# Gate chunks of the first feed-forward: one product of 512 columns for both parts of the activations, the middle tap on ScalarE

**Profile.** How to read it: one execution, slowest core, us unless ns; L and a number is a source line. 1 busy time by engine, 2 the same in 40 slices (tenths; PEclk the granted TensorE clock), 3 DMA queues, 4 the chain that set the end, 5 groups by cost and what they waited for, 6 DMA issues and landing times.

```text
span 1015.3 us, 17802 instructions
## 1 busy us (share of the span) xinstructions
PE 977.7 (96%) x6995; PEld 909.0 (90%) x6995; DVE 816.8 (80%) x1224; ACT 514.6 (51%) x625; POOL 5.1 (1%) x7
## 2 busy tenths in 40 slices
PE   6999969999999999999999998999999999999998
PEld 6999847899999999999999998988889998888886
DVE  5797984799989888799989897888984858855655
ACT  3888265543343445744444445656556465444442
POOL 1000000000000000000000000000000000000000
PEclk9999998999999999999999999999999999999999
DMA  8753321477877766479998985554332557765551
GB/s 242 230 178 125 125 83 45 166 235 238 270 249 247 242 213 224 150 234 313 340 314 297 315 267 125 167 166 125 126 121 97 165 166 241 249 205 174 198 165 42
DMA packets 163163, 199.88 MB, mean 197 GB/s; under 512 B 13232, under 2 KB 138154, under 8 KB 163114
## 3 DMA queue, kind: packets, MB, share of 16 engines
q1 hardware_dynamic: 163114, 199.20, 60.4%
HBM read 198.13 MB, written 1.05 MB: 196 GB/s over the span
## 4 chain that ended last, share of the span: by engine, by line
PE 67%; DVE 19%; ACT 5%; issue 4%; DMA 3%; SPq 0%; DVEq 0%; ACTq 0%
PE psX L1809 11%; PE psX L1844 11%; PE psX L1804 5%; PE psX L1805 5%; DVE wlo L988 4%; PE psA L1804 3%; PE psA L1809 3%; PE psA L1805 3%; ACT whi L505 2%; DMA raw<-in_w_in 2%; PE psX L1814 2%; PE psX L1874 2%; PE psA L1821 2%; PE psX L1815 2%; PE psX L1816 2%
## 5 line engine op out<-in xcount | busy, mean ns | idle before, releaser
L988 DVE TENSOR_TENSOR wlo<-raw,whi 128x2048 fp32r<-128x2048 f32 x151 | 345.2, 2288 | 77.5 <-ACT whi L505 77.1
L505 ACT CAST whi<-raw 128x2048 fp32r<-128x2048 f32 x150 | 286.5, 1912 | 168.2 <-PE psA L1809 66.7
L1804 PE MATMUL psX<-hboth,whi 128*128 128x256 f32 x720 | 175.9, 285 | 0.0
L1805 PE MATMUL psX<-hboth,whi 128*128 128x256 f32 x720 | 174.7, 283 | 0.0
L1809 PE MATMUL psX<-hboth,wlo 128*128 128x256 f32 x1200 | 156.0, 283 | 0.0
L1809 PEld LDWEIGHTS psX<-hboth,wlo 128*128 128x128 f32 x1200 | 151.2, 192 | 2.3
L1804 PEld LDWEIGHTS psX<-hboth,whi 128*128 128x128 f32 x720 | 138.2, 192 | 0.9 <-DVE scr L1546 0.6
L1805 PEld LDWEIGHTS psX<-hboth,whi 128*128 128x128 f32 x720 | 138.2, 192 | 0.3 <-issue 0.2
L1844 PE MATMUL psX<-hboth,whi 128*128 128x512 f32 x480 | 114.4, 391 | 0.0
L1368 DVE SCALAR_TENSOR_TENSOR adacc<-scr,small,adacc 128x256 f32<-128x256 f32 (+1 forms) x175 | 105.4, 602 | 6.2 <-DMA scr<-in_ada_w 0.3
L1844 PEld LDWEIGHTS psX<-hboth,whi 128*128 128x128 f32 x480 | 88.8, 188 | 17.7
(11 more groups left out here) (367 smaller groups left out, 1735.0 us busy)
## 6 DMA issues: line engine op xcount, KB each, us to landing
raw<-in_ffn_w SPq DMA_DIRECT2D x66, 1024.0 KB, 5.3
scr<-in_ada_w SPq DMA_DIRECT2D x36, 1024.0 KB, 7.4
raw<-in_w_in SPq DMA_DIRECT2D x33, 1024.0 KB, 5.6
raw<-in_w_ffn_gate SPq DMA_DIRECT2D x11, 1024.0 KB, 5.4
raw<-in_w_ffn_up SPq DMA_DIRECT2D x11, 1024.0 KB, 5.7
raw<-in_w_ffn_down SPq DMA_DIRECT2D x11, 1024.0 KB, 5.0
raw<-in_w_out SPq DMA_DIRECT2D x8, 1024.0 KB, 5.2
raw<-in_w_ple_gate SPq DMA_DIRECT2D x4, 1024.0 KB, 5.5
```

Source lines behind the costliest of these rows:

```text
L505: a_.copy(whi[b % 3][:, :], raw[b % 3][:, :]).then_inc(sem("hi_ready"), 1)
L988: v_.tensor_tensor(wlo[b % 3][:, :], raw[b % 3][:, :], whi[b % 3][:, :].bitcast(F32), ALU.subtract).then_inc(sem("lo_ready"), 1)
L1804: pe.matmul(dst, wh, xh, start=start, stop=False, skip_group_check=True)
L1805: pe.matmul(dst, wh, xl, start=False, stop=False, skip_group_check=True)
```

**Old kernel.**

| | us |
|---|---|
| median of 3 runs | 1014.82 (1013.05 to 1015.17) |
| the profiled execution | 1017.08 |
| its span, first to last instruction | 1015.3 |
| TensorE busy in the span | 977.7 (96%) |
| VectorE busy | 816.8 (80%) |
| ScalarE busy | 514.6 (51%) |

**Task.**

```python
def conv_glu(h, w_gate, w_up, conv_w, conv_b, w_down):
    S = h.shape[1]
    a = h @ w_gate
    u = h @ w_up
    pad = CONV_WIDTH // 2
    ap = jnp.pad(a, ((0, 0), (pad, pad), (0, 0)))
    c = conv_b
    for j in range(CONV_WIDTH):
        c = c + ap[:, j:j + S] * conv_w[j]
    return (jax.nn.gelu(c, approximate=False) * u) @ w_down
```

**Change tried.** The gate chunks of the first feed-forward (units 1 to 10) take the wide form. The convolution then reads the sum `f_sum` instead of PSUM, and its first instruction (middle tap and bias) moves to ScalarE as `middle_tap`, an activation with the tap as scale and the bias as bias, once for each half. On VectorE the convolution is moved behind the `lo` of the next gate chunk. Unit 0 keeps its old form. TensorE waits for GELU of unit i instead of its convolution ahead of a gate product.

```diff
@@ -205,7 +205,7 @@
         accv = psA[:, :, :].rearrange("p a (b c) -> p (a b) c", b=2)
         wide = psX[:, :, :].rearrange("p (n t) (x s) -> p n t x s", n=2, x=2)
         GATE, UP = 0, 1
-        is_wide = [(0, 1, 1), (0, 0, 1)]
+        is_wide = [(1, 1, 1), (0, 0, 1)]
 
         def sums(f, n):
             return sum(FSTEP - 1 for g in range(f) if is_wide[n][g])
@@ -744,6 +744,14 @@
                         act.wait_ge(sem("wt_used"), b + 3 * i)
                     a_.activation(f_g, f_t if f == 0 else f_sum if is_wide[GATE][f] else psX[:, 0, :].rearrange("p (a s) -> p a s", a=2), ACT.Gelu if f == 0 else ACT.Silu).then_inc(sem("ge_ready"), 1)
 
+                def middle_tap(i):
+
+                    act.wait_ge(sem("gate_sum"), sums(f, GATE) + i + 1)
+                    for t in range(2):
+                        at = [22 * j + 2 + t for j in (1, 3)]
+                        tap, bias = (colsA[:, 2 * i + a:2 * i + a + 1] if isinstance(i, int) else colsA[:, bass.ds(2 * i + a, 1)] for a in at)
+                        a_.activation(f_t[:, t, :], f_sum[:, t, :], ACT.Identity, bias=bias, scale=tap).then_inc(sem("tap_ready"), 1)
+
                 def low_part(i, n, dst, done):
 
                     act.wait_ge(sem("wt_used"), b + 3 * i + (4 if n == UP else 3))
@@ -759,6 +767,8 @@
                         low_part(i, GATE, f_low, "gate_low")
                     hi(b + 5, i)
                     act.wait_ge(sem("actf_ready"), FSTEP * f + i + 1)
+                    if f == 0:
+                        middle_tap(i)
                     gate(i + 1)
                     if is_wide[UP][f]:
                         low_part(i, UP, f_up, "up_low")
@@ -1347,7 +1357,10 @@
                             return colsA[:, 22 * j + 2 * (i + first) + t:22 * j + 2 * (i + first) + t + 1]
                         return colsA[:, bass.ds(2 * i + (22 * j + 2 * first + t), 1)]
                     ft = f_t[:, t, :]
-                    link(v_.tensor_scalar(ft, gatep[:, t, :], tap(1), tap(3), ALU.mult, ALU.add))
+                    if first:
+                        dve.wait_ge(sem("tap_ready"), 2 * i + t + 1)
+                    else:
+                        link(v_.tensor_scalar(ft, gatep[:, t, :], tap(1), tap(3), ALU.mult, ALU.add))
                     link(v_.scalar_tensor_tensor(ft[:, 1:S], gatep[:, t, 0:S - 1], tap(0), ft[:, 1:S], ALU.mult, ALU.add))
                     ins = v_.scalar_tensor_tensor(ft[:, 0:S - 1], gatep[:, t, 1:S], tap(2), ft[:, 0:S - 1], ALU.mult, ALU.add)
                 ins.then_inc(sem("conv_ready"), 1)
@@ -1409,9 +1422,9 @@
                 last = isinstance(i, int) and i == FSTEP - 2
                 if is_wide[GATE][f]:
                     gate_sum(f, i)
+                lo(b + 5, i)
                 if f == 0:
                     conv(f, b + 2, i, 1)
-                lo(b + 5, i)
                 piece(f, i, 0)
                 hidden(f, b + 3, i, 1)
                 if last:
@@ -1457,7 +1470,7 @@
                 peel = (1, 0, ADA_TAIL - 1)[f]
                 for i in range(peel):
                     step(f, b, i)
-                links = [12, 7, 0][f]
+                links = [10, 7, 0][f]
                 chain[0] -= links * peel
                 start = chain[0]
                 chain[1] = links
```

Besides, four semaphores of the kernel's beginning become two that count on: `gain_set` and `cols_ready` are `columns_set` (1, 2), `gam_ready` and `reduced` are `gamma_then_angles` (1, 2). Two of their waits:

```diff
-            act.wait_ge(sem("gam_ready"), 1)
+            act.wait_ge(sem("gamma_then_angles"), 1)
...
-            pe.wait_ge(sem("gain_set"), 1)
+            pe.wait_ge(sem("columns_set"), 1)
```

More of the change, by code:

```diff
@@ L554, in _ @@
             hi(0)
-            act.wait_ge(sem("gain_set"), 1)
+            act.wait_ge(sem("columns_set"), 1)
             for k in range(4, KT):
@@ L634, in _ @@
                     a_.activation(condT, colB("c", 0, 8), ACT.Silu).then_inc(sem("cond_ready"), 1)
-                    act.wait_ge(sem("reduced"), 1)
+                    act.wait_ge(sem("gamma_then_angles"), 2)
                     a_.activation(trig[:, :, 1, :], red, ACT.Sin).then_inc(sem("act_set"), 1)
@@ L1034, in _ @@
             dve.wait_ge(sem("gain_tr"), 1)
-            v_.tensor_copy(gain0[:, :], psW[:, 0, 0:8]).then_inc(sem("gain_set"), 1)
+            v_.tensor_copy(gain0[:, :], psW[:, 0, 0:8]).then_inc(sem("columns_set"), 1)
             for t in range(TT):
@@ L1038, in _ @@
                 v_.tensor_scalar(xn[:, t, :], xtok[:, t, :], row_rs[:, t:t + 1], None, ALU.mult).then_inc(sem("xn_ready"), 1)
-            dve.wait_ge(sem("gain_set"), 1)
+            dve.wait_ge(sem("columns_set"), 1)
             for k in range(4):
@@ L1051, in _ @@
             v_.tensor_copy(colsA[:, :], psS[:, 0:NROW_A])
-            v_.tensor_copy(colsB[:, :], psS[:, P:P + NROW_B]).then_inc(sem("cols_ready"), 1)
-            dve.wait_ge(sem("cols_ready"), 1)
+            v_.tensor_copy(colsB[:, :], psS[:, P:P + NROW_B]).then_inc(sem("columns_set"), 1)
+            dve.wait_ge(sem("columns_set"), 2)
             v_.tensor_scalar(subg, colA("subln"), 1.0 - LAMBDA_INIT, None, ALU.mult)
@@ L1060, in _ @@
             v_.tensor_tensor(ge[:, :, 0, :], gm[:, :, 0, :], mx, ALU.subtract)
-            v_.tensor_tensor(ge[:, :, 1, :], gm[:, :, 1, :], mx, ALU.subtract).then_inc(sem("gam_ready"), 1)
+            v_.tensor_tensor(ge[:, :, 1, :], gm[:, :, 1, :], mx, ALU.subtract).then_inc(sem("gamma_then_angles"), 1)
             v_.tensor_scalar(foxg_q, colB("foxg"), 0.125, None, ALU.mult)
@@ L1095, in angles @@
                     link(v_.scalar_tensor_tensor(red, kr, -c3, red, ALU.mult, ALU.add))
-                    v_.tensor_scalar(red, red, 3.1415925, -3.1415925, ALU.min, ALU.max).then_inc(sem("reduced"), 1)
+                    v_.tensor_scalar(red, red, 3.1415925, -3.1415925, ALU.min, ALU.max).then_inc(sem("gamma_then_angles"), 1)
             Ef, Eb = E[:, 0:4], E[:, 4:8]
```

**Forecast.** TensorE was taken as the limit, VectorE close behind; the new order makes VectorE's cycle 17.46 us against TensorE's 17.10. Over the loop this shifts the end by 6.6 us, 1014.82 to 1021.4, range 1017 to 1024.5.

**After the run.** New time over old: 1.0088, so slower.

The changed kernel takes 1024.3 us (median of 5 runs, 1022.96 to 1027.52) against 1015.17 for the kernel before in the same session (5 runs, 1013.05 to 1016.44): a ratio of 1.0088, 95% interval 1.0074 to 1.0103. It is slower, and a little more so than the forecast of 1021.4, inside the range of 1017.0 to 1024.5. The profiled execution took 1022.96 with a span of 1021.1; the one of before had 1017.08 and 1015.3.

A forecast was written before the change was run, and what follows sets the result against it.

The forecast's parts named there:

- What bounds the kernel: First feed-forward: TensorE limits at 17.28 us a step; VectorE's free cycle is 16.29, so it has 1 us of slack.
- Part 1: Gate products: 16 of 512 columns replace 32 of 256, gaining 0.18 us per chunk, 1.8 together if TensorE stays the limit.
- Part 2: VectorE's work per step: shorter convolution plus gate_sum, falling by 0.79 us.
- Part 3: Convolution behind the split: GELU and the up chunk's cast lose their cover; VectorE's cycle becomes 17.46 us, 1.17 longer.
- What hides the taps: Middle taps on ScalarE, about 0.55 us each, end before the convolution and cost nothing; without the split ahead, 0.6 to 1.3.
- The sum: First step 17.10 us, then seven cycles of 17.46; last split at 370.18, a shift of 6.6 us.
- this choice between 6.6 and 5.0: Last modulation load: 6.6 us shift if it takes as long as before, 5.0 if the median 7.4 us; 6.6 taken.
- some extra waits: Allowance between the forecast of 1021.4 and the range's upper end of 1024.5 us.
- rival 2: Loop: the gate load, issued sooner, overlaps the modulation load, which becomes the wait; 1025.4 us; chance 0.07.
- rival 1: Loop: TensorE stays the limit, faster, with VectorE's cycle under 17.10 us; result 1013.0; chance 0.11.
- Rival 3: Less than the sum: last load is quick and some step is held by TensorE; 1017 to 1020 us; chance 0.12.
- Rival 4: No change: earlier waits at the end (1.59 us for the load, 0.77 for the fold) hide the loss; chance 0.04.

The follow-up runs named there:

- e7: Kernel before with only the middle taps moved to ScalarE, narrow gate, convolution ahead of the split: 1016.61 us, ratio 1.0004.
- e3: Changed kernel with ScalarE's cast of the next up chunk put ahead of GELU in the first feed-forward: 1015.94 us, ratio 0.9995.
- e2: Changed kernel with the convolution put back ahead of the split of the next gate chunk: 1013.83 us, ratio 0.9972 to the kernel before.
- e1: Kernel before, narrow and with all taps on VectorE, with only the split put ahead of the convolution: 1029.93 us, ratio 1.0124.
- e9: Changed kernel with 16 products of zeros in TensorE's idle stretch ahead of the fold: 1022.35 us, ratio 1.0055 to the kernel before.
- e10: Changed kernel as it is, run beside e9 on the same chip: 1024.13 us, ratio 1.0078 to the kernel before.
- e8: As e2, with the fold after output tile 5 of the first feed-forward's last down product: 1013.81 us, ratio 0.9975 to the kernel before.
- e4: Changed kernel with the convolution ahead of the split and all three taps on VectorE: 1020.65 us, ratio 1.0040 to the kernel before.
- e5: Changed kernel itself, run again on another chip: 1025.26 us, ratio 1.0089 to the kernel before.
- e6: Changed kernel with the fold after output tile 5 instead of 2 of the first feed-forward's last down product: 1024.69 us, ratio 1.0082.
- e12: The kernel of e4 without fillers, run beside e11: 1020.14 us, ratio 1.0033 to the kernel before.
- e11: The kernel of e4 with 16 products of zeros ahead of the fold: 1017.81 us, ratio 1.0012 to the kernel before.

**Why the prediction was right, point by point.**

**What bounds the kernel.** The reading held: with VectorE 1 us short of TensorE's pace, latency decides. e7 shows the slack directly.

**Part 1, the wide product.** 16 of them take 3.82 us in the trace after as in the earlier trace rows, so 0.229 us from start to start. It is worth nothing in the changed kernel, as said. That TensorE's step is 17.10 us can be seen in e3, where TensorE is the limit: 17.09. The rule of the Trainium skill that was weighed there (TensorE: Matmul & The Clock Gate, Back-to-back issue gap) would by an estimate have saved 0.04 us a step and not 0.18, so 17.24 us; the trace agrees with the row and not with the rule. TensorE stood 0.3 us a step ahead of the down product, where 0.36 was forecast.

**Part 2, VectorE's work.** The last instruction of the convolution starts 289.76 - 288.10 = 1.66 us behind the first, as worked out (0.63 + 0.40 + 0.63); in e2, where the split stands right behind it, the whole of it takes 302.29 - 300.22 = 2.07 us, where 2.06 was forecast for the old 3.45. As a busy time it is a gain, but it is the smaller part of VectorE's fall in the window: by the shares of the two windows VectorE is busy about 15.2 us of a cycle before and 14.7 after, and 1.81 us of waits have come in.

**Part 3, the order.** This was the cause. From gate_sum, forecast and measured (285.30 = 0): split 0.60 and 0.60, convolution 2.80 and 2.80, GELU 4.98 and 4.98, hidden 5.64 and 5.65, cast 5.52 and 5.52, split of the up chunk 7.47 and 7.44, piece 9.68 and 9.65, split of the down chunk 14.66 and 14.62, next gate_sum 17.46 and 17.42. e1 makes the same two waits by the order alone, and e2 removes them by the order alone.

**What hides the taps.** The two took 1.10 us together, 0.55 each as taken, and were over before the convolution. The other half of that sentence was tested by e2: without the split ahead of them VectorE waits 1.05 us a step for them, within the 0.6 to 1.3 given.

**The sum.** The first step took 233.02 - 215.96 = 17.06 us, where 17.10 was taken. The last split of the loop came at 369.61 (forecast 370.18), the piece at 381.51 (381.99), the additions at 386.36 (386.8). In this trace the first gate_sum already starts 0.24 us earlier than the convolution of before; from there the additions are 6.37 us late, where 6.6 was forecast. The last modulation load was as late as before (1.57 against 1.59), so it moved with the split, and this choice between 6.6 and 5.0 was right. Two details of the end were off and cost nothing: TensorE's last down product started 2.8 us later (377.29 before, 380.09 after), not 3 to 4, and three output tiles stand ahead of the fold, not two.

**What the sum left out.** The slower products behind TensorE's wait at the end. The prediction says that the last down product moves by 3 to 4 us and then waits for the fold in any case, and counts that as free. The wait was indeed free for the work that follows it; but it grew from 0.77 to 4.03 us, the clock fell in it, and the products behind it, which the additions wait for, took 1.8 times as long: 1.8 us by e9 and e10. The Trainium skill (TensorE: Matmul & The Clock Gate, What's actually happening) says that an idle stretch throttles TensorE to half its clock and that activity releases it. These traces agree (0.52 and 0.63 of the clock behind the 4.03 us), though behind a shorter stretch, as told below, only most of them do. I had not drawn on it. With the idle stretch filled, the changed kernel is 1022.35 - 1016.61 = 5.7 us slower than before (ratio interval: 4.1 to 7.1), and its stage takes 175.69 - 169.34 = 6.35 us more in the trace, where the steps of the sum gave 6.6. Without the filling it is 7.5 to 9.1 us slower in the three sessions. The other steps of the sum held to within 0.6 us.

**What stays open.** In the two traces of the changed kernel from the sessions with 9.1 us the stage took only 7.4 us more than before. So some 1.7 us of these medians lie elsewhere. One place where executions differ can be seen: behind the second feed-forward TensorE stands 2.17 us idle (2.16 in some) for the high part of the next activations, ahead of 621.38 in the trace of before and of 628.76 in that of the changed kernel. Behind it the granted clock is 0.50 before (window 622 to 624) and 1.00 after (630 to 632). The same wait was followed by the low clock in ten of the fourteen traces, and not in those of the changed kernel (twice), e2 and e8. From the last reduction of the second feed-forward to the first of the third it is 234.8 to 234.9 us with it and 233.4 without: 1.5 us, in which the edits have no part. That is why the two spans differ by 5.8 us and not by 7.4. Whether this seam also makes up the rest of the 9.1 us isn't shown, since only one execution of each run has a trace.

**Luck in the number.** The medians moved by 9.1 us, where 6.6 was forecast, and 1024.3 is 0.2 below the upper end of the range. What lay between the forecast and that end was given as "some extra waits", not as a clock that falls. By the time alone the 1025.4 of rival 2 would have fitted better than the 1021.4 of the forecast; it is the trace that tells them apart.

**Rivals.** TensorE as the limit and faster, rival 1, would have had a cycle under 17.10: it did not happen here, but e2 makes it happen, at -2.9 us (1.8 by the rival). A load as the wait, rival 2: it feared for the modulation load, which the gate load, now issued sooner, would slow; its median stayed at 7.4 us. What grew is the gate load itself, 7.4 us in the median where before it had 5.4, and nothing in the loop waited for either. Rival 3 needed a quick last load or a step held by TensorE; neither came. Rival 4 needed the waits at the end to absorb the shift; the one for the load was there again behind the later split (1.57 us), and the one for the fold grew.

**What to carry to other kernels.**

When an engine with slack is given a new order, write down the start of each step of one free cycle, on all engines that hand work to each other, and look for what ran beside the step that was moved: here one split of 2.2 us had covered both an activation and the cast behind it in the same queue, and moving it cost 10 us (e2 against the changed kernel), though each engine had the same work in both. Keep the part that shortens work and undo the part that uncovers latency, each measured alone and together: of this change the wide product with its sum alone lost (+3.9 us), the tap alone did nothing, the two together gained 2.9, and the order lost all of it. An engine's wait is free only as long as the engine comes out of it as fast as it went in: where TensorE's wait grew from 0.8 to 4.0 us here, the slower products behind it cost 1.0 to 1.9 us, and the sum has to have a term for that.

**What the runs showed of the hardware that I had not expected.**

- TensorE's granted clock fell to half around an idle stretch of 3.6 to 4.0 us (changed kernel, e4, e5, e6, e10, e12), and in e1 with two stretches of 2.09 and 2.37 us and 2.4 us of products between them (0.50 of the clock from 394 to 396). It did not fall with 1.7 us idle at this place in e3. The low clock then lasted for 3 to 6 us of dense products.
- Behind one and the same idle stretch of 2.17 us, at the end of the second feed-forward, it fell in ten of the fourteen traces and stayed at 1.00 in four: 1.5 us between executions.
- Sixteen products of zeros in the stretch kept it at 1.00 (e9, e11), though nothing reads what they compute.
- Executions of one kernel differ by several microseconds on one chip (the kernel before: 1012.5 to 1019.73 in 21 runs), and the longer ones have the lower mean clock (0.997 at 1013.82, 0.989 at 1017.87). In the trace of before the clock is low in the windows from 140 to 144, 150 to 158 and 622 to 626 us, where no edit of this case reaches; the last of these is the stretch that differs between traces.
